# Moving the norm's multiplication of attention weight pieces from GpSimd to VectorE

**Trace summary.** How to read it: one execution, slowest core, us unless ns; L and a number is a source line. 1 busy time by engine, 2 the same in 40 slices (tenths; PEclk the granted TensorE clock), 3 DMA queues, 4 the chain that set the end, 5 groups by cost and what they waited for, 6 DMA issues and landing times.

```text
span 2556.4 us, 28698 instructions
## 1 busy us (share of the span) xinstructions
PE 2446.8 (96%) x11353; PEld 2009.7 (79%) x11353; DVE 1271.8 (50%) x1257; ACT 786.1 (31%) x1045; POOL 124.8 (5%) x80
## 2 busy tenths in 40 slices
PE   7999889999999999998999999979999999999998
PEld 5788768888888888867777777767788888888887
DVE  5767674434333434466665656553434444444344
ACT  4543542111111111145555555542211111111112
POOL 1000010000000000011110111001000000000001
PEclk9999999999999999999999999979999999999999
DMA  3111011111111111120111101021211111111111
GB/s 116 58 58 49 25 33 50 49 49 46 44 49 49 49 49 49 34 83 25 34 34 34 33 26 32 25 85 55 58 50 49 49 43 47 49 49 49 49 33 66
DMA packets 167166, 122.63 MB, mean 48 GB/s; under 512 B 5072, under 2 KB 148672, under 8 KB 167104
## 3 DMA queue, kind: packets, MB, share of 16 engines
q1 hardware_dynamic: 165360, 117.52, 15.1%
q10 hardware_dynamic: 1744, 4.32, 0.6%
HBM read 113.37 MB, written 8.45 MB: 48 GB/s over the span
## 4 chain that ended last, share of the span: by engine, by line
PE 88%; DVE 5%; ACT 3%; issue 3%; ACTq 1%; DMA 0%; POOL 0%; DVEq 0%
PE ps L619 66%; PE ps L804 8%; PE ps L915 3%; PE ps L851 3%; PE ps L838 2%; PE ps L819 1%; PE ps L667 1%; PE ps L816 1%; ACT kh L1190 1%; DVE rstd L1346 1%; DVE kv_tmp L1716 0%; PE ps L663 0%; DVE wl L1316 0%; DVE resid L1359 0%; ACT kh L1195 0%
## 5 line engine op out<-in xcount | busy, mean ns | idle before, releaser
L619 PE MATMUL ps<-xh,wh 128*128 128x512 f32 x1680 | 523.5, 393 | 10.6 <-DVE wl L1316 10.1
L619 PE MATMUL ps<-xl,wh 128*128 128x512 f32 x1680 | 518.2, 390 | 0.0
L619 PE MATMUL ps<-xh,wl 128*128 128x512 f32 x1680 | 518.0, 389 | 0.0
L619 PEld LDWEIGHTS ps<-xh,wh 128*128 128x128 f32 x1680 | 315.1, 188 | 81.4 <-issue 16.4
L1353 DVE TENSOR_TENSOR tmp<-ps,rstd 128x1024 f32<-128x1024 f32 x96 | 117.3, 1224 | 506.0 <-PE ps L619 506.0
L619 PEld LDWEIGHTS ps<-xh,wl 128*128 128x128 f32 x1680 | 315.7, 188 | 65.9
L619 PEld LDWEIGHTS ps<-xl,wh 128*128 128x128 f32 x1680 | 315.7, 188 | 65.7
L1359 DVE TENSOR_TENSOR resid<-ps,resid 128x1024 f32<-128x1024 f32 x216 | 261.6, 1222 | 187.9 <-PE ps L619 187.5
L974 ACT ACTIVATE wh<-raw 128x1024 fp32r<-128x1024 f32 x193 | 201.6, 1049 | 402.2 <-PE ps L619 349.7
L1316 DVE TENSOR_TENSOR wl<-raw,wh 128x1024 fp32r<-128x1024 f32 x193 | 238.8, 1241 | 169.6 <-ACT wh L974 169.5
L619 PE MATMUL ps<-hh,wh 128*128 128x512 f32 x704 | 219.4, 393 | 1.7 <-DVE hl L1585 1.7
(11 more groups left out here) (186 smaller groups left out, 2792.2 us busy)
## 6 DMA issues: line engine op xcount, KB each, us to landing
raw<-in_w_ffn_in SPq DMA_DIRECT2D x88, 512.0 KB, 3.8
raw<-in_w_ffn_out SPq DMA_DIRECT2D x44, 512.0 KB, 3.3
raw<-in_w_rec_in SPq DMA_DIRECT2D x16, 512.0 KB, 4.0
raw<-in_w_kvf SPq DMA_DIRECT2D x16, 512.0 KB, 3.9
xin<-in_x SPq DMA_DIRECT2D x4, 1024.0 KB, 10.1
raw<-in_w_rec_out SPq DMA_DIRECT2D x8, 512.0 KB, 4.0
raw<-in_w_q SPq DMA_DIRECT2D x8, 512.0 KB, 3.7
spill<-resid SPq DMA_DIRECT2D x8, 512.0 KB, 2.6
```

The source lines that it names most:

```text
L619: last = pe.matmul(acc[:, h], w, v[:, h], start=(first and p == 0), stop=(final and p == 2))
```

**Starting point.**

| | before |
|---|---|
| time, median of 3 runs | 2560.55 us (2559.9 to 2560.63) |
| span of the profiled execution | 2556.4 us |
| TensorE matmul busy | 2446.8 us (96%) |
| VectorE busy | 1271.8 us (50%) |
| ScalarE busy | 786.1 us (31%) |
| GpSimd busy | 124.8 us (5%) |
| GpSimd's multiplications by the gain, 25 | 47.5 us, 1911 ns each |
| GpSimd's output scaling, 8 | 19.4 us, 2426 ns each |

**Computes.**

```python
def rmsnorm(x, g):
    y = xf * lax.rsqrt(jnp.mean(xf * xf, axis=-1, keepdims=True) + EPS)
    return (y * g.astype(jnp.float32)).astype(x.dtype)

p = rmsnorm(xs, norm_kv) @ w_kvf          # K, V and the forget logits
q = (rmsnorm(h, norm_mix[1]) @ w_q)       # Q, 16 heads of 64
s = q @ k.T * HEAD_DIM ** -0.5 + c[q] - c[k]      # causal, c: summed log forget gates
o = softmax(s) @ v
h = h + o @ w_o
```

**Patch.** VectorE performs the multiplications for the pieces of the pairs, at three fixed steps of a pair: the next Q piece after V3 of unit 0, the next V piece after V3 of unit 4, the K piece of the pair after that behind V0 of unit 7. K of pair 1 is multiplied on VectorE just before pair 0. GpSimd keeps the first pieces (forget, K, Q and V of pair 0), the selector rows and the output scaling; in a pair it no longer waits for the low halves of Q.

```diff
+GAIN_AT = {(0, "V3"): "Q", (4, "V3"): "nextV", (7, "V0"): "next K"}
...
-            def pool_pair(i, uses, next_k=None, with_p=True):
-                pool.wait_ge(ql_ready, i * 2 + 2)
-                if with_p:
-                    gain_piece(uses["Q"], GAIN["Q"])
+            def pool_pair(i, with_p=True):
                 if not (isinstance(i, int) and i == 0):
                     scale_o(i - 1)
+                    pool.wait_ge(o_scaled, i)
                 if with_p:
-                    pool.wait_ge(o_added, i * UNITS + 4)
-                    gain_piece(uses["nextV"], GAIN["V"])
-                    if next_k is not None:
-                        gain_piece(next_k, GAIN["K"])
                     pool.wait_ge(s_filled, i * (2 * QB) + 2 * QB)
-                    pool.wait_ge(w_gained, GAINED["V"](i + 1) + (next_k is not None))
                     select(i + 1)
...
-            gain_piece(att_uses(0)["K"], GAIN["K"])
-            pool.wait_ge(w_gained, GAINED["K"](1))
...
+            def gain_piece(use, gain):
+
+                slot, count = use
+                dve.wait_ge(loaded[slot], count * 16)
+                w = raw[slot][:, :].rearrange("p (k n) -> p k n", k=KT)
+                g = vec[:, gain:gain + KT].unsqueeze(2).broadcast_to([P, KT, P])
+                dve.tensor_tensor(w, w, g, ALU.mult).then_inc(w_gained, 1)
+
+            gain_piece(att_uses(0)["K"], GAIN["K"])
...
+                    if with_p and (u, step) in GAIN_AT:
+                        kind = GAIN_AT[u, step]
+                        if kind == "next K":
+                            if next_k is not None:
+                                gain_piece(next_k, GAIN["K"])
+                        else:
+                            gain_piece(uses[kind], GAIN[kind[-1]])
                     if with_p and (u, step) in LO_AT:
                         split_lo(uses[LO_AT[u, step]])
```

More of the change, by code:

```diff
@@ L589, in _ @@
             select(0)
-            gain_piece(att_uses(0)["K"], GAIN["K"])
-            pool.wait_ge(w_gained, GAINED["K"](1))
-            pool_pair(0, att_uses(0), att_uses(None, 0, 0)["K"])
-            with pool.Fori(0, (PAIRS - 2) // 2 - 1) as it:
+            pool_pair(0)
+            with pool.Fori(0, (PAIRS - 2) // 2) as it:
                 for d in range(2):
[L595 to L600, removed]
+                    pool_pair(it * 2 + (d + 1))
+            pool_pair(PAIRS - 1, with_p=False)
             scale_o(PAIRS - 1)
@@ L1702, in low_o, with pair @@
                                   ALU.subtract).then_inc(ol_ready, 1)
-            def pair(i, uses, with_p=True):
+            def gain_piece(use, gain):
[5 more added lines that the diff above has]
+            gain_piece(att_uses(0)["K"], GAIN["K"])
+            def pair(i, uses, next_k=None, with_p=True):
                 for j in range(2):
@@ L1762, in pair @@
                         split_lo(pieces.use("attE", OUT_AT[u, step]))
-            pair(0, att_uses(0))
-            with dve.Fori(0, (PAIRS - 2) // 2) as it:
+            pair(0, att_uses(0), att_uses(None, 0, 0)["K"])
+            with dve.Fori(0, (PAIRS - 2) // 2 - 1) as it:
                 for d in range(2):
-                    pair(it * 2 + (d + 1), att_uses(None, it, d))
+                    nxt = att_uses(None, it, 1) if d == 0 else att_uses(None, it + 1, 0)
+                    pair(it * 2 + (d + 1), att_uses(None, it, d), nxt["K"])
+            final = (PAIRS - 2) // 2 - 1
+            pair(PAIRS - 3, att_uses(None, final, 0), att_uses(None, final, 1)["K"])
+            pair(PAIRS - 2, att_uses(None, final, 1))
             pair(PAIRS - 1, att_uses(PAIRS - 1, None, 1), with_p=False)
```

**Predicted.** TensorE was taken to bound the kernel (96% busy). Losses of 6.3 us in three pairs and 2.4 us in four, 8.7 us, less about 0.5 us at the first pair, led to 2568.5 us, range 2560 to 2575.

**After the run.** The kernel now needs 0.73% more time.

The changed kernel takes 2579.83 us in the median of four runs (2574.49 to 2581.41), against 2560.59 us for the kernel before beside it. The ratio is 1.0073, with a 95% interval of 1.0061 to 1.0085: slower, by about 19 us. The profiled execution took 2578.45 us, with a span of 2576.6 us.

What follows compares the result with a forecast made beforehand.

Steps and rivals of the forecast that it cites:

- The multiplications cost nothing on VectorE: In each pair, three multiplications go to VectorE's gaps; the first overruns by some 0.05 us, so almost no cost.
- No gain from freeing GpSimd: GpSimd's multiplications by the gain held up nobody on the path, so taking them off it saves no time.
- The scaling will meet the low halves of the second head, and the stand grows by 2.1 us: Scaling, started once rinv lands, covers 1297.6 to 1300.0; VectorE loses 2.1 us there and TensorE waits that much longer.
- TensorE waits that much longer: Where a pair begins, TensorE's wait grows by what VectorE loses to the scaling, 2.1 us.
- Which pairs meet: Of seven pairs, three inside a loop turn lose 2.1 us each, four behind a loop return 0.6 us each.
- The saving at the first pair, 0.5 us: At the first pair, GpSimd's K multiplication no longer meets VectorE's low K half, saving about 0.5 us.

**Why the prediction was wrong.**

The main cause of the loss is that the change takes a wait out of GpSimd's program, the wait for the low Q halves (the low parts of the two heads' Q, which VectorE computes at the start of a pair). GpSimd's scaling of the previous pair's output then starts before VectorE's last low Q half and holds it up by about 2.1 us. TensorE stands 1.9 to 2.3 us longer, and behind that stand its clock is at half. With that one wait put back and everything else as changed, the kernel took 2560.94 us, a ratio of 0.9999 (0.9989 to 1.0008) to the kernel before. With only the scaling put first in the kernel before, it took 2581.29 us, as long as the changed kernel's 2579.83 us. Below, a meeting is a pair in which the scaling starts ahead of the last low Q half and holds it up; the pairs are counted from 0.

- **The multiplications cost nothing on VectorE: right.** It was said that they fit the gaps of a pair. With the wait back, 21 of them, 25.1 us of VectorE's time, leave the time unchanged.
- **No gain from freeing GpSimd: right.** The same run shows that cost and gain together come to nothing; it does not measure them apart.
- **The scaling will meet the low halves of the second head, and the stand grows by 2.1 us: right in size.** The forecast put its start at the landing of the broadcast. In four of seven pairs the last low Q half went from 1.22 us to between 3.26 and 3.38 us, and at pair 1 TensorE's stand went from 1.65 to 3.99 us. But the scaling started only 0.04 to 0.54 us ahead of that operation, so which pairs meet hangs on tenths of a microsecond.
- **"TensorE waits that much longer" as the whole price of a meeting: the step that failed.** The forecast counted only the stand. Behind it the granted clock at pair 1 was 0.50, the level of 1.2 GHz, for the next 3.6 us, in each of the four pairs with a meeting the next matmul took 0.79 us in place of 0.49 or 0.50, and these pairs became 4.4 to 5.0 us longer. With eight matmuls added per pair in the changed kernel, whose result is overwritten and which fill part of the stand, the low Q half was still slow, 3.31 us, but in two of the pairs with a meeting (4 and 6) the clock stayed full and they took 68.5 us in place of 71.3. The same eight matmuls in the kernel before gave 66.4 us for these pairs, so in them about 2.1 us of a meeting are the stand and about 2.7 us go with the clock. In pair 2 of the changed kernel with the added matmuls the clock fell all the same, and why it did stays open. The kernel before had a sign of this: two pairs behind a loop return stood 2.79 and 2.60 us before their first score tile, had a mean clock of 0.95, and took 71.5 and 72.1 us beside 66.4 to 66.8 for the others.
- **Which pairs meet: partly wrong.** Three pairs were to meet fully, those inside a loop turn (2, 4 and 6), and four to lose 0.6 us. Pairs 1 and 7 were counted among those behind a loop return, where ScalarE delivers Q late. But the late delivery belongs to a return between turns: in pairs 3 and 5 VectorE waited 3.27 and 3.33 us for Q, and they lost 1.13 and 0.36 us, near the 0.6. Pairs 1 and 7 stand at the loop's entry and exit; VectorE waited 0.85 us for Q in pair 1 and not at all in pair 7, and both met in full. Pair 2 escaped, because its low Q half started 0.31 us ahead of the scaling.
- **The saving at the first pair, 0.5 us:** the low K half there did go from 2.91 to 1.21 us, but the pair only from 64.34 to 64.23 us, so 0.1 us.

The count of meetings hardly matters for the miss: at 2.1 us each, the four that came would have made 8.4 us, and they made 18.67 us. The other three pairs made 1.53 us, where 0.6 us each would be 1.8.

**What to carry to other kernels.**

When work moves off an engine, look at what the moved work, and the wait in front of it, had held back: here the Q multiplication kept an output scaling out of VectorE's critical stretch, and one wait put back restores the time. A lengthened stand of TensorE had two prices here, the stand itself and the slower clock behind it, so price one from stretches of the same trace in which the clock is below 1.00. An interference that depends on which of two operations starts first is to be ordered by a semaphore, not left to a DMA's landing.

**What the runs showed of the hardware.**

VectorE's two-input operations on SBUF and GpSimd's scaling do not share time, one waits out the other: a low Q half that started 0.04 us behind the scaling took 3.38 us, one that started 0.31 us ahead of it took 1.22 us, and then the scaling took 3.16 us in place of 2.35. A VectorE operation with one of its inputs in PSUM was not held up: the drain that started at 1304.01, in the midst of that scaling, took its usual 0.69 us. The Trainium skill (SBUF — State Buffer, "Who interferes with whom") states this as an exclusive lock held for a whole instruction, taken by whichever starts first, and only against VectorE operations with two SBUF inputs or in a two-port mode; the trace agrees for two SBUF inputs, with the numbers just given, and no run here shows the two-port mode.

TensorE's clock reacted to stands shorter than the ones that were to be explained. In the kernel before, one of 2.79 us was followed by a stretch at the lower level: the next matmul took 0.72 us in place of 0.49. With the wait put back in the changed kernel, TensorE stood 2.75 us in pair 5, its next matmul took 0.79 us, and the pair's mean clock was 0.95. In pair 1 of the same run a stand of 1.77 us was followed by a matmul of 0.61 us, and the pair had a mean clock of 0.97 and took 68.19 us, against 66.70 in the kernel before. The length of a stand alone does not decide it: in pairs 3 and 5 of the changed kernel the matmul behind stands of 3.53 and 3.67 us took 0.49 us, and the one behind the next stand, of 1.78 and 1.36 us, took 0.79 us. With the eight matmuls added to the changed kernel, pairs 2 and 4 both stood 1.75 us behind them, and the clock fell in pair 2 (0.66 in the next 4.5 us) and stayed full in pair 4. What decides it was not tested. The Trainium skill (TensorE: Matmul & The Clock Gate, "Part 1: The HAM clock gate") has the clock at two levels, set by how busy TensorE has lately been. The trace agrees: 0.50 behind a stand of 3.99 us that ended at 1236.40, and full again by 1244 us.

Eight matmuls whose result nobody reads made the kernel before faster, by 0.22% (0.12% to 0.32%): the pairs behind a loop return, 3 and 5, went from a mean clock of 0.95 to 1.00 and 0.98, and became 2.16 and 1.46 us shorter.
